# Expert gate and up weights loaded in 1 KB rows instead of 8 KB runs

## The chip, the cores and the metric

The kernel runs on one core of a Trainium2 chip. The metric is the device time of one execution in microseconds (us), lower is better; the times given are medians of several runs.

## What is computed

One inference step of a one-layer hybrid encoder over 512 prompt frames and 64 sample frames (576 tokens, width 1024, float32): two kinds of attention, an output projection, and then the part that this case is about, a mixture of 64 experts, of which each token uses 6. Cut to the core:

```python
def moe_ffn(h, p):                       # h: tokens x 1024
    ...                                  # comb: weight of each expert for each token, 6 of 64 are not zero
    g = jnp.einsum('td,edf->tef', h, p['w_gate'])     # w_gate: 64 x 1024 x 256
    u = jnp.einsum('td,edf->tef', h, p['w_up'])       # w_up:   64 x 1024 x 256
    a = jax.nn.silu(g) * u * comb[..., None]
    routed = jnp.einsum('tef,efd->td', a, p['w_down'])  # w_down: 64 x 256 x 1024
    shared = (jax.nn.silu(h @ p['w_sg']) * (h @ p['w_su'])) @ p['w_sd']
    return routed + shared
```

The contraction over the 1024 channels may be taken in any order, as long as the tokens' channels and the rows of the weights are paired alike.

## The kernel before

Everything sits in one on-chip buffer, `arena`, of 128 partitions. The kernel runs through attention and routing first. Routing gives each expert one or more work items of 64 token rows; there are 90 items for 64 experts here, so some experts have one item and others two or three. The normalized tokens (`HT`, channels on partitions) are turned back to rows and stored to a scratch tensor `h2_rows` in HBM, from which items gather their rows.

- **The rows.** TensorE transposes `HT` into two banks, ScalarE copies them to `H2S` (L1172 to L1174) and stores them (L1176). The copies put channel 8q + k at column 128k + q.
- **The expert loop on TensorE.** For each item `gate_up(j)` (L924 to L930) multiplies the 64 gathered rows, transposed in `HGT`, with gate and up weights, in 8 steps of k; `turn_in` (L921) transposes the rows of the next item; `down(before)` (L935) is the down projection of the item before; L950 transposes the activation. Before the first item of an expert TensorE waits for `exp_ld[j]`, that is for all three weights of that expert.
- **The loads.** SyncE's queue issues them. There are four buffers for gate and up (16 KB a partition each) and four for down (8 KB each). `refill` waits until the first item of expert e has done its gate and up step (`gu_done`, an expert's other items have no load), and then issues gate and up of expert e + 4 with `load_wide` (L338, L339); it then waits for a down step and issues down of expert e + 3 (L342):

```python
            for j in range(4):
                refill(j, j, j > 0)
            with sp.Fori(0, NE // 4 - 2) as g:
                for j in range(4):
                    refill(g * 4 + (j + 4), j, True)
```

  So the queue moves gate, up and down of one expert, 1 MB each, and then waits for TensorE again. An item whose expert is the same as the one before reads the buffers a second time.

  Each partition takes 8 rows of 256 floats of `w_gate[e]` that follow each other in HBM (`(p k) n`), one run of 8 KB.
- **Before the loop.** Four experts' gate and up are loaded as soon as the output projection is done (from 500 us), and four down weights once the rows of `h2_rows` are stored (L349, from 532 us).
- **Gathers and scatters.** GpSimd issues an indirect load of each item's rows (L512) and an indirect store of its results (L520), 128 half rows of 2 KB each.
- **The shared expert.** Its weights `w_sg` and `w_su` go into `WSG = GU[0]` with the rearrangement `kp`, `(k p) n`, 256 floats (1 KB) a row (L375, L376), at the loop's end.

Of the kernel before, what the change touches and what calls it, by code (L numbers as in the profile page):

```python
# [19 lines left out]
P = 128  # L20
D = 1024
KC = D // P
# [11 lines left out]
FE = 256  # L34
# [11 lines left out]
def build(nc, x_prompt, x_sample, cache_a_k, cache_a_v, cache_b_k, cache_b_v, c_prompt, c_sample, w_ada, b_ada,  # L46
# [3 lines left out]
    with ctx:  # L50
# [5 lines left out]
        bank = [ctx.enter_context(nc.psum_tensor(f"bank{i}", [P, 512], F32)) for i in range(8)]  # L56
        top = [0]

        def take(n):
            top[0] += n  # L60
            assert top[0] <= N_ARENA, top[0]
            return top[0] - n

        def at(base, *shape, dt=F32):
            n = 1
            for s in shape:
                n *= s
            v = arena[:, base:base + n]
            if dt != F32:
                v = v.bitcast(dt)  # L70
            if len(shape) == 2:
                v = v.rearrange("p (a b) -> p a b", b=shape[1])
            elif len(shape) == 3:
                v = v.rearrange("p (a b c) -> p a b c", b=shape[1], c=shape[2])
            return v
# [3 lines left out]
        a_ring = take(3 * 4096)  # L79
        a_att = take(KC * T * 2 + KC * PAST + NT * D + PT * D)  # L80
# [26 lines left out]
        H2S = at(a_tmp, NT, D)  # L107
        SA = at(a_tmp + 2048, 2, T)

        GU = [RING[0], RING[1], RING[2], at(a_att, KC, 512)]  # L110
        DN = [at(a_att + 4096 + 2048 * i, 2, D) for i in (3, 0, 1, 2)]
        gu_base = [a_ring + 4096 * i for i in range(3)] + [a_att]
        GUE = [at(b, 2, KC, FE) for b in gu_base]
        GE = [w[:, 0, :, :] for w in GUE]
        UE = [w[:, 1, :, :] for w in GUE]
        WSG, WSD = GU[0], DN[0]

        HG = [at(a_tmp + 512 * i, 512) for i in range(2)]
# [124 lines left out]
        lt_done, lt_evac, logit_done, sc_ready, h2t_done, h2_evac = map(sem, ("lt_done", "lt_evac", "logit_done", "sc_ready", "h2t_done", "h2_evac"))  # L243
# [4 lines left out]
        exp_ld = [sem(f"exp_ld{i}") for i in range(4)]  # L248
# [62 lines left out]
        def _(sp):  # L311
# [23 lines left out]
                for view, a, b in parts:  # L335
                    sp.dma_start(RING[g % 3][:, :, a:b], view).then_inc(ring_ld[g % 3], 16)
            def load_wide(e, j):
                sp.dma_start(GE[j], w_gate[0, bass.ds(e, 1)].rearrange("e (p k) n -> p (e k) n", k=KC)).then_inc(exp_ld[j], 16)  # L338
                sp.dma_start(UE[j], w_up[0, bass.ds(e, 1)].rearrange("e (p k) n -> p (e k) n", k=KC)).then_inc(exp_ld[j], 16)  # L339

            def load_down(e, j):
                sp.dma_start(DN[j], w_down[0, bass.ds(e, 1)].rearrange("e (f p) n -> p (e f) n", p=P)).then_inc(exp_ld[j], 16)  # L342
# [3 lines left out]
            for j in range(4):  # L346
                load_wide(j, j)
# [6 lines left out]
            def refill(e, j, down):  # L354

                first = sp.value_load(START[0:1, bass.ds(e + 1, 1)], min_val=1, max_val=NI)
                sp.wait_ge(gu_done, first)
                load_wide(e + 4, j)
                if down:
                    first = sp.value_load(START[0:1, bass.ds(e, 1)], min_val=1, max_val=NI)  # L360
                    sp.wait_ge(dn_done, first + 1)
                    load_down(e + 3, (j + 3) % 4)
# [20 lines left out]
            for t in range(NT):  # L383
# [4 lines left out]
                r = ROWS[t]  # L388
                rows = y_rows[t * P * YK:(t * P + r) * YK, :].rearrange("(p k) d -> p k d", k=YK)
                for k, part in YB[t]:  # L390
                    sp.dma_start(part[0:r], rows[:, k:k + part.shape[1], :]).then_inc(yb_ld[t], 16)
            for t in range(NT):
                sp.wait_ge(y_ready, t + 1)
                r = ROWS[t]
# [168 lines left out]
        def _(pe):  # L563
# [92 lines left out]
            for n in range(6):  # L656
                g = G_IN + n
                pe.wait_ge(ring_ld[g % 3], ring_count(g))
                w = RING[g % 3]
# [4 lines left out]
                for t in range(NT if n % 3 == 2 else 4):  # L664
# [9 lines left out]
                    else:  # L674
                        pe.wait_ge(before, base + (3 if t < 2 else 5))
                        r = ROWS[t]
# [15 lines left out]
            for j in range(PT):  # L692
                for a in range(2):
                    q = 2 * NT + 2 * j + a
                    pe.wait_ge(kb_evac, q - 1)
                    b = bank[5 + 2 * (q % 2)]
# [161 lines left out]
            w = [RING[(G_OUT + n) % 3] for n in range(2)]  # L858
# [31 lines left out]
            for t in range(NT):  # L890
                if t >= 2:
                    pe.wait_ge(h2_evac, t - 1)
                r = ROWS[t]
# [8 lines left out]
            for u in range(NT * TOPK):  # L902
                t, k = divmod(u, TOPK)
# [19 lines left out]

            def gate_up(j):  # L924
                for k in range(KC):
                    w = GUE[j][:, :, k, :]
                    for n in range(2):
                        last = pe.matmul(bank[0][n * SLOT:n * SLOT + SLOT, 0:2 * P].rearrange("p (g f) -> p g f", f=P), HGT[:, k % 4, k // 4, :],  # L928
                                         w[:, :, n * P:n * P + P], start=(k == 0), stop=(k == KC - 1))
                last.then_inc(gu_done, 1)  # L930
# [7 lines left out]
            def item(i, j, before):  # L938

                pe.wait_ge(hgt_ready, i + 1)  # L940
                gate_up(j)
                pe.wait_ge(hg_staged, i + 2)
                pe.sem_inc(pe_mark)
                turn_in()
                pe.wait_ge(ae_ready, i + 1)
                pe.wait_ge(yo_ready, i + 1)
                down(before)
                pe.wait_ge(ac_ready, i + 1)
                pe.sem_inc(pe_mark)
                pe.transpose(bank[2][:, 0:P], AC, IDENT).then_inc(at_done, 1)  # L950
# [5 lines left out]
            with pe.Fori(0, NE // 4) as g:  # L956
                e = g * 4
# [21 lines left out]
            for t in range(NT):  # L979
                if t == 4:  # L980
                    pe.wait_ge(acc_ready, 1)
                r = ROWS[t]
# [7 lines left out]
        def _(act):  # L990
            n = [0]
# [176 lines left out]
            for t in range(NT):  # L1168
                r = ROWS[t]
                b = 6 if t % 2 == 0 else 0  # L1170
                act.wait_ge(h2t_done, t + 1)
                rows = H2S[0:r, t, :].rearrange("p (k q) -> p k q", q=P)  # L1172
                act.copy(rows[:, :, 0:64], bank[b][0:r, :].rearrange("p (q k) -> p k q", k=KC))
                act.copy(rows[:, :, 64:P], bank[b + 1][0:r, :].rearrange("p (q k) -> p k q", k=KC)).then_inc(h2_evac, 1)  # L1174
                act.wait_ge(h2_evac, t + 1)
                act.dma_start(h2_rows[t * P:t * P + r, :], H2S[0:r, t, :]).then_inc(h2_stored, 16)  # L1176
            for s in range(2):
# [18 lines left out]
            with act.Fori(0, pairs) as g:  # L1196
                for x in range(2):
                    i = g * 2 + x
# [494 lines left out]
```

## Time and profile before

| | |
|---|---|
| median of 3 runs | 1272.03 us (1267.1 to 1273.0) |
| the profiled execution's own time | 1267.1 us |
| its span in the profile | 1265.3 us |
| expert loop, first to last gate and up step | about 565 to 1170 us |
| loads of the loop (experts 4 to 63) | 571 to 1154 us, 188.7 MB |
| TensorE busy | 1116.6 us, 88% of the span |
| mean granted TensorE clock | 0.942 |

The profile's views give microseconds from the start of the span. PE is TensorE's matmul, PEld its weight loads, DVE VectorE, ACT ScalarE, POOL GpSimd, SPq the queue of SyncE. A DMA share of 1.00 says that packets filled the 16 DMA engines for the whole stretch; as packets of an engine overlap a little, it can pass 1. A packet in these views is one contiguous run that a DMA engine moves.

### The profile page before, as it was taken

What the parts mean: (1) busy time and instruction counts of PE and PEld (TensorE: products, weight loads), DVE (VectorE), ACT (ScalarE), POOL (GpSimd) and SP (SyncE); (2) the same over time, 40 slices, a digit from 0 to 9 for tenths busy, and PEclk for the clock granted to TensorE, in tenths of its full rate; (3) what the DMA queues carried; (4) which work ended last, traced back from release to release, by engine and by line L of the source; (5) the groups of instructions that cost most, each with busy time, mean ns of one, the idle gap of its engine ahead of it and who ended that gap; (6) DMA issues with size and microseconds to landing.
All of it is one profiled execution on the core that took longest, in us unless ns stands there. A gap on an engine that the chain in (4) does not pass through costs nothing.

```text
span 1265.3 us, 19553 instructions
## 1 busy us (share of the span) xinstructions
PE 1116.6 (88%) x6570; PEld 650.9 (51%) x6571; DVE 391.4 (31%) x936; ACT 324.9 (26%) x708; POOL 306.6 (24%) x500
## 2 busy tenths in 40 slices
PE   3899999988999899469999889989999989999960
PEld 1676576455666644344555445544555445454730
DVE  2200010275464223542222222222222222222687
ACT  2100100287565201212222222222222222222111
POOL 1000100101222100053333333333333333333122
PEclk9799999989897899779999999999999999999995
DMA  9811231122540001827889999997889999798652
GB/s 323 294 67 67 82 126 67 63 80 78 189 167 34 1 1 59 336 90 282 311 326 417 415 410 411 405 408 294 315 340 388 408 413 397 292 413 318 281 176 75
DMA packets 80748, 304.18 MB, mean 240 GB/s; under 512 B 13206, under 2 KB 15320, under 8 KB 63496
## 3 DMA queue, kind: packets, MB, share of 16 engines
q1 hardware_dynamic: 63800, 268.26, 54.7%
q0 software_dynamic: 16256, 33.08, 7.0%
q10 hardware_dynamic: 656, 2.36, 0.5%
q8 instruction: 23, 0.38, 0.1%
q14 instruction: 13, 0.11, 0.0%
HBM read 290.26 MB, written 33.82 MB: 256 GB/s over the span
## 4 chain that ended last, share of the span: by engine, by line
PE 76%; DMA 10%; DVE 7%; ACT 2%; issue 2%; POOL 1%; SPq 0%; POOLq 0%; DVEq 0%; ACTq 0%
PE bank L928 23%; PE bank L935 12%; DMA arena<-in_w_down 8%; PE bank L620 6%; PE bank L621 6%; PE bank L679 4%; PE bank L866 4%; PE bank L921 4%; PE bank L790 2%; PE bank L605 2%; PE bank L950 1%; DVE arena L1627 1%; PE bank L613 1%; PE bank L817 1%; PE bank L766 1%
## 5 line engine op out<-in xcount | busy, mean ns | idle before, releaser
L928 PE MATMUL bank<-arena 128*64 128x256 f32 x2880 | 336.4, 387 | 31.2 <-DMA arena<-in_w_down 15.5
L928 PEld LDWEIGHTS bank<-arena 128*64 128x64 f32 x2880 | 206.6, 139 | 135.4 <-issue 45.7
L935 PE MATMUL bank<-arena 128*64 128x512 f32 x728 | 176.3, 605 | 0.6 <-DVE arena L1585 0.6
L1591 DVE TENSOR_TENSOR arena<-arena,bank 128x128 f32<-128x128 f32 x90 | 26.0, 288 | 349.8 <-ACT arena L1200 349.8
L512 POOL DMA_INDIRECT arena<-h_rows,arena x93 | 98.2, 1056 | 82.7 <-POOL arena L509 78.2
L520 POOL DMA_INDIRECT y_rows<-arena x91 | 93.2, 1024 | 86.0 <-POOL arena L517 81.3
L620 PE MATMUL bank<-arena 128*128 128x288 f32 x320 | 105.6, 413 | 2.2 <-DVE arena L1278 2.2
L621 PE MATMUL bank<-arena 128*128 128x288 f32 x320 | 105.3, 412 | 0.0
L1585 DVE COPY arena<-bank 128x512 f32<-128x512 f32 x91 | 63.0, 692 | 113.2 <-PE bank L935 113.2
L1200 ACT ACTIVATE arena<-bank 128x128 f32<-128x128 f32 x90 | 25.0, 278 | 235.9 <-PE bank L928 235.9
L1203 ACT COPY arena<-bank 128x128 f32<-128x128 f32 x90 | 23.9, 265 | 218.8 <-PE bank L950 218.8
L935 PEld LDWEIGHTS bank<-arena 128*64 128x64 f32 x728 | 44.2, 136 | 67.8 <-issue 67.0
L620 PEld LDWEIGHTS bank<-arena 128*128 128x128 f32 x320 | 61.6, 193 | 20.1 <-DVE arena L1278 2.4
L621 PEld LDWEIGHTS bank<-arena 128*128 128x128 f32 x320 | 61.8, 193 | 17.3
L517 POOL COPY arena<-arena 128x1 uint32 x91 | 16.5, 181 | 223.5 <-DVE arena L1585 223.5
L921 PE MATMUL bank<-arena 128*128 128x128 f32 x364 | 59.8, 287 | 3.1 <-ACT arena L1191 3.1
L1593 DVE COPY arena<-bank 128x512 f32<-128x512 f32 x90 | 62.3, 692 | 0.0
L1191 ACT COPY arena<-arena 128x512 f32<-128x512 f32 x92 | 57.2, 621 | 3.4 <-DMA arena<-h_rows,arena 3.4
L1200 ACT ACT_TABLE_LOAD x45 | 57.7, 1283 | 0.8
L921 PEld LDWEIGHTS bank<-arena 128*128 128x128 f32 x364 | 38.1, 140 | 37.9 <-issue 37.9
L679 PE MATMUL bank<-arena 128*128 128x512 f32 x128 | 55.9, 593 | 0.0
L431 POOL DMA_DIRECT2D out<-arena x2 | 1.8, 901 | 221.5 <-ACT arena L1044 130.3
(266 smaller groups left out, 1161.0 us busy)
## 6 DMA issues: line engine op xcount, KB each, us to landing
arena<-in_w_gate SPq DMA_DIRECT2D x64, 1024.0 KB
arena<-in_w_up SPq DMA_DIRECT2D x64, 1024.0 KB
arena<-in_w_down SPq DMA_DIRECT2D x64, 1024.0 KB
arena<-in_w_ada SPq DMA_DIRECT2D x12, 2048.0 KB, 7.9
arena<-in_w_in SPq DMA_DIRECT2D x6, 2048.0 KB, 10.1
arena<-y_rows SPq DMA_DIRECT2D x2, 3072.0 KB, 14.1
arena<-in_w_out SPq DMA_DIRECT2D x2, 2048.0 KB, 8.2
arena<-y_rows SPq DMA_DIRECT2D x2, 2048.0 KB, 16.2
```

Source lines behind the costliest of these rows:

```text
L512: pool.indirect_dma_start(HG[x], None, h2_halves, bass.IndirectOffsetOnAxis(ap=ICUR[:, x:x + 1], axis=0), bounds_check=2 * T - 1, oob_is_e ...
L520: pool.indirect_dma_start(y_halves, bass.IndirectOffsetOnAxis(ap=ICUR[:, 2 + x:3 + x], axis=0), YO[x], None, bounds_check=2 * T * YK - 1, ...
L620: pe.matmul(bank[a][:, 0:TH], lw, src[:, k, 0:TH], start=(k == 0), stop=(k == KC - 1))
L621: last = pe.matmul(bank[b][:, 0:TH], lw, src[:, k, TH:T], start=(k == 0), stop=(k == KC - 1))
L679: last = pe.matmul(bank[t][:, :], HT[:, k, t * P:t * P + P], w[:, k, :], start=(k == 0), stop=(k == KC - 1))
L921: last = pe.transpose(bank[1][:, c * P:c * P + P], HGS[:, c * P:c * P + P], IDENT)
L928: last = pe.matmul(bank[0][n * SLOT:n * SLOT + SLOT, 0:2 * P].rearrange("p (g f) -> p g f", f=P), HGT[:, k % 4, k // 4, :], w[:, :, n * P: ...
L935: last = pe.matmul(bank[3][n * SLOT:n * SLOT + SLOT, :], AE[:, f, :], DN[j][:, f, 512 * n:512 * n + 512], start=(f == 0), stop=(f == 1))
L1191: act.copy(HGS, HG[x]).then_inc(hg_staged, 1)
L1200: act.activation(SI, bank[0][:, 0:P], ACT.Silu).then_inc(silu_done, 1)
L1585: dve.tensor_copy(YO[x], bank[3][:, :]).then_inc(yo_ready, 1)
L1593: dve.tensor_copy(hgt, bank[1][:, :]).then_inc(hgt_ready, 1)
```

## The change

Partition p gets, for each k, row 128k + p of the expert's weights instead of row 8p + k, in the layout that the shared expert already uses: 8 runs of 1 KB for each partition and weight instead of one of 8 KB. Gate and up columns now lie side by side in one 512-column row of the buffer. TensorE reads them through a view of the same shape (two runs of 128 columns, now 256 columns apart instead of 2048). `H2S` keeps channels in natural order, so ScalarE's two copies read and write plain rows. Nothing is changed in the order of the work, the waits, the buffers or the bytes.

```diff
-        gu_base = [a_ring + 4096 * i for i in range(3)] + [a_att]
-        GUE = [at(b, 2, KC, FE) for b in gu_base]
-        GE = [w[:, 0, :, :] for w in GUE]
-        UE = [w[:, 1, :, :] for w in GUE]
         WSG, WSD = GU[0], DN[0]
...
             def load_wide(e, j):
-                sp.dma_start(GE[j], w_gate[0, bass.ds(e, 1)].rearrange("e (p k) n -> p (e k) n", k=KC)).then_inc(exp_ld[j], 16)
-                sp.dma_start(UE[j], w_up[0, bass.ds(e, 1)].rearrange("e (p k) n -> p (e k) n", k=KC)).then_inc(exp_ld[j], 16)
+                sp.dma_start(GU[j][:, :, 0:FE], w_gate[0, bass.ds(e, 1)].rearrange("e (k p) n -> p (e k) n", p=P)).then_inc(exp_ld[j], 16)
+                sp.dma_start(GU[j][:, :, FE:2 * FE], w_up[0, bass.ds(e, 1)].rearrange("e (k p) n -> p (e k) n", p=P)).then_inc(exp_ld[j], 16)
...
             def gate_up(j):
                 for k in range(KC):
-                    w = GUE[j][:, :, k, :]
+                    w = GU[j][:, k, :].rearrange("p (g f) -> p g f", f=FE)
...
-                rows = H2S[0:r, t, :].rearrange("p (k q) -> p k q", q=P)
-                act.copy(rows[:, :, 0:64], bank[b][0:r, :].rearrange("p (q k) -> p k q", k=KC))
-                act.copy(rows[:, :, 64:P], bank[b + 1][0:r, :].rearrange("p (q k) -> p k q", k=KC)).then_inc(h2_evac, 1)
+                act.copy(H2S[0:r, t, 0:512], bank[b][0:r, :])
+                act.copy(H2S[0:r, t, 512:D], bank[b + 1][0:r, :]).then_inc(h2_evac, 1)
```

## Rows read from the trace of the kernel before

**Rows 1.** The profile's page: busy time by engine, and the DMA packets by size.

```profile
PE 1116.6 (88%) x6570; PEld 650.9 (51%) x6571; DVE 391.4 (31%) x936; ACT 324.9 (26%) x708; POOL 306.6 (24%) x500
...
DMA packets 80748, 304.18 MB, mean 240 GB/s; under 512 B 13206, under 2 KB 15320, under 8 KB 63496
```

**Rows 2.** Windows of the loop: length, busy of each engine, clock, DMA share, GB/s.

```profile
570.00:661.00 91.00, 88.93 (x632) 46.18 (x630) 23.15 (x42) 23.83 (x49) 33.38 (x55) 1.00 0.79 306
661.00:844.00 183.00, 167.92 (x1178) 87.29 (x1174) 43.06 (x78) 44.25 (x91) 63.92 (x104) 0.99 1.01 411
844.00:960.00 116.00, 113.91 (x808) 59.08 (x806) 29.78 (x54) 30.65 (x63) 43.94 (x71) 1.00 0.86 332
960.00:1051.00 91.00, 84.96 (x591) 44.29 (x589) 21.52 (x39) 21.51 (x45) 32.31 (x54) 0.98 1.01 403
1051.00:1097.00 46.00, 45.13 (x323) 23.35 (x320) 11.59 (x21) 12.67 (x26) 17.21 (x28) 1.00 0.81 321
1097.00:1154.00 57.00, 53.59 (x373) 27.40 (x372) 14.90 (x27) 14.56 (x31) 20.91 (x34) 1.00 1.01 406
```

**Rows 3.** Waits, whole trace: us in total, times, longest.

```profile
SPq L338 <- PE bank L928: 402.0, 60, 31.9
...
PE bank L928 <- DMA arena<-in_w_down: 15.5, 10, 2.6
```

**Rows 4.** Timeline of TensorE: start, duration, instruction, idle before and its releaser.

```profile
629.28 0.66 PE L921 MATMUL bank<-arena 128*128 128x128 f32 x4
...
635.67 0.66 PE L921 MATMUL bank<-arena 128*128 128x128 f32 x4
...
719.75 3.67 PE L928 MATMUL bank<-arena 128*64 128x256 f32 x32 [1.84 <-DMA arena<-in_w_down]
...
728.62 5.36 PE L928 MATMUL bank<-arena 128*64 128x256 f32 x32 [2.47 <-DMA arena<-in_w_down]
...
734.49 1.94 PE L935 MATMUL bank<-arena 128*64 128x512 f32 x8
```

**Rows 5.** Instructions of L338, gate loads issued in 661:844, 960:1051 and 1097:1154.

```profile
L338 SPq DMA_DIRECT2D arena<-in_w_gate x21: 332/333/342, 662.0 to 829.5; - x21
...
L338 SPq DMA_DIRECT2D arena<-in_w_gate x11: 332/333/337, 961.0 to 1038.7; - x11
...
L338 SPq DMA_DIRECT2D arena<-in_w_gate x6: 333/333/336, 1097.0 to 1136.3; - x6
```

**Rows 6.** DMA view of 505:515, 537:541, 20:30, 1155:1159 and 1156:1158.

```profile
DMA packets 584, 4.27 MB, mean 427 GB/s; under 512 B 63, under 2 KB 63, under 8 KB 63
...
DMA packets 423, 1.67 MB, mean 417 GB/s; under 512 B 16, under 2 KB 16, under 8 KB 423
...
DMA packets 1923, 3.87 MB, mean 387 GB/s; under 512 B 32, under 2 KB 32, under 8 KB 1923
...
DMA packets 1237, 1.27 MB, mean 317 GB/s; under 512 B 25, under 2 KB 1228, under 8 KB 1237
...
DMA packets 581, 0.59 MB, mean 293 GB/s; under 512 B 8, under 2 KB 581, under 8 KB 581
```

**Rows 7.** The same view of 1154:1158, the first 4 us of the shared loads.

```profile
DMA packets 1030, 1.13 MB, mean 282 GB/s; under 512 B 38, under 2 KB 993, under 8 KB 1030
```

**Rows 8.** DMA queues in 570:1154: packets, MB, share of 16 engines.

```profile
q1 hardware_dynamic: 33603, 188.69, 80.7%
q0 software_dynamic: 13787, 27.35, 12.4%
```

**Rows 9.** Timeline: ScalarE's copy, the down preload, the loop's first transpose.

```profile
521.95 0.57 ACT L1173 COPY arena<-bank 128x512 f32<-128x512 f32 x1
...
531.89 2.09 SPq L342 DMA_DIRECT2D arena<-in_w_down  x4
...
562.35 0.79 PE L921 MATMUL bank<-arena 128*128 128x128 f32 x4 [3.10 <-ACT arena L1191]
```

**Rows 10.** Timeline of SyncE's queue at the shared loads.

```profile
1152.75 0.58 SPq L376 DMA_DIRECT2D arena<-in_w_shared_up  x1
1153.37 3.04 SPq L377 DMA_DIRECT2D arena<-in_w_shared_down  x1
```

## The prediction, made before the changed kernel was run

> **What bounds the kernel now.** I began with the page. TensorE is busy 88% of the span [rows 1], which looks like a kernel bound by TensorE, but one average says little here, since the change touches only the loads of the expert loop. So I read the loop in windows, cut where the DMA share changes [rows 2]. The reader is to see two kinds of stretch. In 661 to 844, 960 to 1051 and 1097 to 1154 us (331 us in all) the 16 DMA engines are full, share 1.01, at 403 to 411 GB/s. In 570 to 661, 844 to 960 and 1051 to 1097 (253 us) the share is 0.79, 0.86 and 0.81. TensorE is near its limit in both, since the two rates lie close together: an item costs TensorE 6.39 us, one L921 to the next [rows 4], and only an expert's first item calls for 3 MB. Where experts have one item each, the DMA engines can't keep up and the four buffers run down; where they have two or three, the buffers fill again.
>
> Next the waits, to see which side ends last. SyncE's queue waited 402 us for `gu_done` at L338, 60 times, so loads start when a buffer is free and none waits for the queue. TensorE waited for weights only 15.5 us in all, 10 times [rows 3]. The timeline shows what such a wait looks like: gate and up of an item start 1.84 and 2.47 us late, released by the down load [rows 4]. The buffers, about three experts deep, hide nearly the whole shortage, but they are used up: in the crowded stretches more DMA work can only come out as time.
>
> **What the change adds.** Bytes stay the same. Gate and up of an expert (2 MB) were 256 packets of 8 KB and become 2048 of 1 KB. The question is the price of a packet, and the trace has all sizes alone [rows 6]. I divide the engine time of a full window (16 engines times its length) by its packets:
> - 8 KB, 505 to 515: 160 us / 521 (584 less the 63 small ones) = 307 ns, 427 GB/s.
> - 4 KB, 537 to 541: 64 us / 423 = 151 ns.
> - 2 KB, 20 to 30: 160 / 1923 = 83.2 ns, 387 GB/s; a KB costs 41.6 ns where the 8 KB packets had 38.4.
> - 1 KB, the shared expert's gate and up, which have exactly the new layout: 1155 to 1159, 64 / 1237 = 51.7 ns, 317 GB/s; 1156 to 1158 alone 32 / 581 = 55.1 ns, 293 GB/s; and from the first microsecond on, 64 / 1030 = 62.1 ns [rows 7], which holds the start.
>
> From 8 KB to 2 KB the step fits a fixed 9 ns or so beside the bytes, and that alone would make 1 KB about 48 ns. The 1 KB rows lie above it. I take 51.7 ns, the longest window, with 46 to 56 as the bounds of the likely case: the low one because 2 MB is short and a long stream may overlap better, the high one from the 2 us window.
>
> An expert's loads then need:
> - before: gate and up 256 x 307 / 16 = 4.91 us, down 256 x 151 / 16 = 2.42 us;
> - after: gate and up 2048 x 51.7 / 16 = 6.62 us. Extra 1.71 us for each expert.
>
> Gathers and scatters (share 12.4% of 584 us [rows 8], 72 us) are not touched. In the crowded stretches 21 + 11 + 6 = 38 experts are loaded [rows 5]: 38 x 1.71 = 65 us. In the free ones 22 of the 60 [rows 3, 5]: 37.6 us, against a free share of 0.22 x 91 + 0.15 x 116 + 0.20 x 46 = 46.6 us [rows 2], so these are hidden, though in 844 to 960 (10 experts, 17.1 us against 17.4) with nothing left.
>
> Against the 65 us stands a credit. Each crowded stretch ends when an expert of two or three items comes, 12.8 us of TensorE or more for some 9 us of DMA work (4.91 + 2.42 + two items' gathers and scatters at 72/90 us each). TensorE then already leads by some 4 or 5 us, which it can lose before the end of the stretch moves. Three stretches, 5 us each as an estimate: 15 us. Sum: 65 - 15 = +50 us.
>
> **What costs nothing, and why.**
> - TensorE's view of the weights: the same 32 instructions, the same runs of 128 columns. They take 3.67 us for 32 x 256 columns, 0.45 ns a column, and L935's 8 x 512 plain columns 1.94 us, 0.47 ns [rows 4]. So the old distance between runs cost nothing that the new one could give back or add to; bound 0 to 0.1 us an item, at most 9 us, taken as 0.
> - ScalarE's ten copies take 0.57 us each in their permuted form [rows 9] before the change; a plain one could save or lose 0.1 us, 1 us in all, beside VectorE's routing chain, which ends later. Cover: 30 us until the first transpose at 562.35.
> - The preload of four experts: 4 x 6.62 = 26 us instead of 20, from 500 us on, so it ends at about 528 and meets the stores of `h2_rows`. The down loads are issued at 531.89 and the loop starts at 562.35, on a gathered item [rows 9], so 20 us of cover remain.
> - SyncE's queue will be held longer. With 2048 small packets ahead of it the shared down load took 3.04 us to issue [rows 10]. In the loop that delays only instructions that would join the same full queue behind those packets; if it let the engines run dry it would be rival 3.
> - TensorE's clock: after the wait of 2.47 us the next gate and up took 5.36 instead of 3.67 us [rows 4]. There will be more such waits. Each costs 1.7 us of TensorE in a stretch where DMA sets the pace, so nothing; if the cover is gone, in a free stretch, 1.7 us each.
>
> **The rivals.**
> 1. *The loop becomes DMA-bound in the crowded stretches* (my forecast), 46 to 56 ns a packet. At 46 ns: 5.89 us, 0.98 x 38 - 15 = +22. At 56 ns: 7.17 us, 2.26 x 38 = 86, plus 10 x 2.26 - 17.4 = 5 us that no longer fit into 844 to 960, less 15: +76. Chance 0.70.
> 2. *Not slower: 1 KB packets cost no more a byte than 2 KB ones.* At 41.6 ns gate and up take 5.32 us, extra 0.41 us, 38 x 0.41 = 16 us, which is the size of the credit, so about 1272 us, at most 1285. It decides below (15 + 6) / 38 = 0.55 us extra, that is up to 42.7 ns. For it speaks that the 1 KB windows are short, lie beside a scatter and a gather, and follow directly on the start of the queue. Against it speak all three of them [rows 6, 7]. The trend from 8 to 2 KB is mild, too. Chance 0.16, of which a third lies above the point of decision.
> 3. *Something beside the packets' own time limits short ones* (the making of the packets, or a held SyncE queue that restarts with gaps), as the first 4 us show: 62.1 ns [rows 7], 7.95 us, extra 3.04 us. 38 x 3.04 = 115, and the free stretches overflow by 22 x 3.04 - 46.6 = 20: less 15, +120 us, about 1390. Against it: the next microseconds are already better. Chance 0.14.
>
> The Trainium skill speaks for rival 2: "DMA: Bandwidth & Descriptors", section Specifications, has 512 B as the least transfer for line rate, and "Advanced Engine Details and Errata", Clock Domains, gives 42 to 43 ns for an unobstructed descriptor of 1 KB. By that price gate and up would take 5.4 us and the kernel, as an estimate, about 1275 to 1280 us. The trace doesn't agree so far: 51.7 to 62.1 ns for the same size [rows 6, 7], and I go by the trace.
>
> **How the numbers follow.** The sum is made against the profiled execution: 1267.1 + 50 = 1317. That execution was the fastest of the three runs, 5 us below their median of 1272.03, so a median would be 1322. I say 1320. The likeliest case alone spans 1272 + 22 to 1272 + 76, 1294 to 1348. Below it lies rival 2, above it rival 3; leaving out most of rival 3 and half of rival 2, the range is 1285 to 1350. A measurement of this kernel can tell about 0.5%, 6 us. Faster by more needs an effect that no row shows: 0.02. Within 0.5%: two thirds of rival 2, 0.10. Slower: 0.88.
>
> **What would show the steps right.** Under 2 KB there should be some 146,000 packets (15,320 + 131,072 [rows 1]). In the loop the DMA share should stay near 1 nearly throughout, at about 340 to 350 GB/s instead of 403 to 411 (3 MB an expert in 9.0 us, with gathers). The last gate load, at 1136.3 us before [rows 5], should be issued at about 1185. TensorE's wait for weights before L928 should rise from 15.5 us to some 50 or more, and its busy time by some us of halved clock. SyncE's 402 us at L338 should shrink. Item time and all that lies before 560 us and after the loop should stay. The forecast is wrong if a long stream of 1 KB packets runs near 45 ns, if the free stretches absorb less (the order of experts matters there), or if the wait shows up in the gathers instead, because short packets change how the two queues share an engine.

## The result, and the profile after

The changed kernel takes 1306.79 us (median of 4 runs, 1302.07 to 1310.03) against 1272.19 us before: a ratio of 1.0284, 95% interval 1.0254 to 1.0314. By the medians it is 35 us slower, by the ratio 36. The direction and the range held; I had said 1320 us.

The page of the changed kernel: busy time, packets, the chain of work that ended last, and the group of gate and up (its L924 is L928 of before):

```profile
span 1303.8 us, 19553 instructions
...
PE 1130.0 (87%) x6570; PEld 656.3 (50%) x6571; DVE 391.3 (30%) x936; ACT 324.9 (25%) x708; POOL 306.5 (24%) x500
...
DMA packets 195436, 304.18 MB, mean 233 GB/s; under 512 B 13206, under 2 KB 146392, under 8 KB 194568
...
PE 68%; DMA 12%; DVE 7%; SPq 7%; issue 2%; ACT 2%; POOL 1%; POOLq 0%; DVEq 0%; ACTq 0%
...
L924 PE MATMUL bank<-arena 128*64 128x256 f32 x2880 | 348.1, 397 | 55.4 <-DMA arena<-in_w_down 42.4
```

The instructions are the same in number and the bytes are the same, 304.18 MB. Only the packets went up, by 114,688, as counted ahead (146,392 under 2 KB) [rows 1].

Where the 35 us lie is best seen in windows of the loop, cut at the same experts' loads as before: length, busy time of each engine, clock, DMA share, GB/s.

```profile
572.00:664.00 92.00, 89.95 (x642) 46.74 (x638) 23.15 (x42) 23.84 (x49) 33.50 (x56) 1.00 0.88 302
664.00:866.00 202.00, 175.24 (x1175) 90.59 (x1172) 43.02 (x78) 44.30 (x92) 63.80 (x104) 0.95 1.07 370
866.00:983.00 117.00, 114.85 (x814) 59.59 (x814) 29.93 (x55) 30.89 (x64) 44.44 (x73) 1.00 0.97 333
983.00:1083.00 100.00, 87.06 (x586) 45.05 (x585) 21.39 (x40) 21.50 (x45) 31.86 (x53) 0.95 1.07 365
1083.00:1128.00 45.00, 44.13 (x314) 22.78 (x313) 11.53 (x21) 12.28 (x24) 17.16 (x28) 1.00 0.94 326
1128.00:1191.00 63.00, 55.24 (x373) 28.22 (x373) 14.21 (x27) 13.90 (x29) 20.73 (x33) 0.97 1.07 369
```

Against [rows 2] the three crowded stretches grew from 183 to 202, 91 to 100 and 57 to 63 us, 34 us in all by these rounded cuts. The three free ones stayed, 91, 116 and 46 then, 92, 117 and 45 now, while their DMA share rose from 0.79, 0.86 and 0.81 to 0.88, 0.97 and 0.94: there the extra work went into idle time. In the crowded ones the engines are full at 365 to 370 GB/s where it was 403 to 411.

The issues of the same loads on SyncE's queue tell it more exactly. Against before, the changed kernel is 2.4 us late when the first crowded stretch begins and 21.6 when it ends, 21.6 and 31.1 at the second, 31.1 and 38.6 at the third, where the shared expert's gate is issued (first before, then after):

```profile
1152.32 0.38 SPq L375 DMA_DIRECT2D arena<-in_w_shared_gate  x1
```

```profile
1190.88 0.38 SPq L371 DMA_DIRECT2D arena<-in_w_shared_gate  x1
```

That is 19, 10 and 7 us, 36 in all, and nothing in the free stretches. Outside the loop only 2.5 us came up, ahead of the preload, in code that the change doesn't touch.

TensorE's wait for weights, from its waits and its timeline:

```profile
PE bank L924 <- DMA arena<-in_w_down: 42.4, 19, 4.4
```

```profile
690.50 5.36 PE L924 MATMUL bank<-arena 128*64 128x256 f32 x32 [4.11 <-DMA arena<-in_w_down]
...
698.51 3.67 PE L924 MATMUL bank<-arena 128*64 128x256 f32 x32
...
719.62 3.67 PE L924 MATMUL bank<-arena 128*64 128x256 f32 x32 [1.94 <-DMA arena<-in_w_down]
...
729.54 5.09 PE L924 MATMUL bank<-arena 128*64 128x256 f32 x32 [3.52 <-DMA arena<-in_w_down]
...
738.95 3.67 PE L924 MATMUL bank<-arena 128*64 128x256 f32 x32 [1.61 <-DMA arena<-in_w_down]
...
1062.79 5.36 PE L924 MATMUL bank<-arena 128*64 128x256 f32 x32 [1.98 <-DMA arena<-in_w_down]
...
1153.89 3.67 PE L924 MATMUL bank<-arena 128*64 128x256 f32 x32 [2.92 <-DMA arena<-in_w_down]
```

19 waits of 42.4 us instead of 10 of 15.5 [rows 3], the longest 4.4 instead of 2.6. After the waits of 4.11 and 3.52 us a part of the group runs with a halved clock (granted 0.50 in 729.5 to 731.5 us), after those of 1.94 and 1.61 it doesn't (1.00). The length of the wait alone doesn't decide it: after 1.98 us the group took 5.36 us, after 2.92 us it took 3.67. The lower clock shows in the busy time of all groups, 348.1 us instead of 336.4.

What the long stream of 1 KB packets costs could be read in the preload, where nothing else moves, 506 to 516 us in the DMA view:

```profile
DMA packets 3498, 3.54 MB, mean 354 GB/s; under 512 B 53, under 2 KB 3497, under 8 KB 3497
...
q1 hardware_dynamic: 3497, 3.53, 109.3%
```

With the 53 small packets taken off, 160 us of engine time went to 3445 packets of 1 KB: 46.4 ns each, against the 51.7 that I had read from 4 us of the shared loads [rows 6]. The window 508 to 516 us alone gives 47.0. The share of 109% says that packets of an engine overlap by 9%.

### The profile page after: what moved, and what is told of

It reads as the page before. It is cut to its first block, busy times and chain, and to the rows that moved or that the text cites. A ratio compares the mean times of both kernels' runs of the same rounds, so it can differ in the third digit from the quotient of the medians.

```text
span 1303.8 us, 19553 instructions
## 1 busy us (share of the span) xinstructions
PE 1130.0 (87%) x6570; PEld 656.3 (50%) x6571; DVE 391.3 (30%) x936; ACT 324.9 (25%) x708; POOL 306.5 (24%) x500
## 2 busy tenths in 40 slices
DMA packets 195436, 304.18 MB, mean 233 GB/s; under 512 B 13206, under 2 KB 146392, under 8 KB 194568
## 4 chain that ended last, share of the span: by engine, by line
PE 68%; DMA 12%; DVE 7%; SPq 7%; issue 2%; ACT 2%; POOL 1%; POOLq 0%; DVEq 0%; ACTq 0%
PE bank L924 19%; DMA arena<-in_w_down 10%; PE bank L931 9%; PE bank L616 6%; PE bank L617 6%; SPq L335 4%; PE bank L675 4%; PE bank L862 4%; PE bank L917 3%; PE bank L786 2%; PE bank L601 2%; SPq L338 1%; DVE arena L1622 1%; PE bank L813 1%; PE bank L609 1%
## 5 line engine op out<-in xcount | busy, mean ns | idle before, releaser
L924 PE MATMUL bank<-arena 128*64 128x256 f32 x2880 | 348.1, 397 | 55.4 <-DMA arena<-in_w_down 42.4
L924 PEld LDWEIGHTS bank<-arena 128*64 128x64 f32 x2880 | 211.6, 142 | 166.2 <-issue 79.8
L508 POOL DMA_INDIRECT arena<-h_rows,arena x93 | 98.2, 1056 | 82.5 <-issue 49.8
L931 PEld LDWEIGHTS bank<-arena 128*64 128x64 f32 x728 | 44.2, 136 | 67.8 <-issue 67.0
L675 PE MATMUL bank<-arena 128*128 128x512 f32 x128 | 55.9, 592 | 0.0
L862 PE MATMUL bank<-arena 128*128 128x512 f32 x128 | 55.1, 592 | 0.0
```

The lines of the kernel that those rows point to most:

```text
L508: pool.indirect_dma_start(HG[x], None, h2_halves, bass.IndirectOffsetOnAxis(ap=ICUR[:, x:x + 1], axis=0), bounds_check=2 * T - 1, oob_is_e ...
L675: last = pe.matmul(bank[t][:, :], HT[:, k, t * P:t * P + P], w[:, k, :], start=(k == 0), stop=(k == KC - 1))
L862: last = pe.matmul(bank[WOB[t][n]][:, :], OT[:, k, t * P:t * P + P], w[n][:, k, :], start=(k == 0), stop=(k == KC - 1))
L931: last = pe.matmul(bank[3][n * SLOT:n * SLOT + SLOT, :], AE[:, f, :], DN[j][:, f, 512 * n:512 * n + 512], start=(f == 0), stop=(f == 1))
```

## The experiments

**Which part of the change costs.** Two kernels each take one half of the new layout, the buffer or the order in HBM; both leave runs of 1 KB.

```diff
# e1: the changed kernel, with the order in HBM of before (and its ScalarE copies)
-  GU[j][:, :, 0:FE], w_gate[...].rearrange("e (k p) n -> p (e k) n", p=P)
+  GU[j][:, :, 0:FE], w_gate[...].rearrange("e (p k) n -> p (e k) n", k=KC)
# e2: the kernel before, with the order in HBM (and the copies) of the change
-  GE[j], w_gate[...].rearrange("e (p k) n -> p (e k) n", k=KC)
+  GE[j], w_gate[...].rearrange("e (k p) n -> p (e k) n", p=P)
```

> The order in HBM is that of before again (partition p takes rows 8p to 8p+7, 8 KB that follow each other in HBM), but the buffer keeps the changed layout, gate and up side by side in 512-column rows, so every run in the buffer is 1 KB. If the length of the runs that a DMA engine moves sets the cost, this is as slow as the changed kernel, about 1307 us, with some 195,000 packets. If it is the order of the reads in HBM (rows of one partition 128 KB apart), it comes back to about 1272 us.

> The other half alone: the HBM order of the change, the buffers and TensorE's view of before. Packet length as the cause: 1307 us again. The buffer layout or TensorE's view of it as the cause: 1272 us.

e1 took 1309.39 us, ratio 1.0335 (1.0261 to 1.0408); e2 took 1310.33 us, 1.0308 (1.0215 to 1.0402). Either half alone costs all of it. So it is neither the 128 KB between a partition's rows in HBM nor the buffer layout nor TensorE's view, but the length of the runs, which both have. In the preload (508 to 516 us) a packet took 46.3 ns in e1, 47.1 in e2 and 47.0 in the changed kernel, and each shows the number of packets of the changed kernel, here on e1's page:

```profile
DMA packets 195436, 304.18 MB, mean 232 GB/s; under 512 B 13206, under 2 KB 146392, under 8 KB 194568
```

The scalar copies alone, e7:

```diff
-                rows = H2S[0:r, t, :].rearrange("p (k q) -> p k q", q=P)
-                act.copy(rows[:, :, 0:64], bank[b][0:r, :].rearrange("p (q k) -> p k q", k=KC))
+                act.copy(H2S[0:r, t, 0:512], bank[b][0:r, :])
...
```

> The kernel before with only ScalarE's two copies changed to plain rows (the channels of the gathered tokens are then paired with the wrong rows of gate and up, so the experts compute something else; routing and the work are the same). Expected 1272 us, no change: the copies take 0.57 us each and lie beside the routing. If the copies hold a part of the change, up to 3 us either way.

It took 1270.61 us, ratio 0.9996 (0.9955 to 1.0037): no change within the measurement.

**How the loss follows the length of the runs.** The buffers and view of before with 2 and 4 KB, and the changed kernel with 512 B (the diff is shortened: `w_gate[...]` stands for the expert's weights, `w_up` is treated alike, and e8 also reads its columns through another view):

```diff
# e3, e4: c = 2 or 4 rows of a partition follow each other; H2S is permuted to match
+  GE[j].rearrange("p (a c) n -> p a (c n)", c=2), w_gate[...].rearrange("e (a p c) n -> p (e a) (c n)", p=P, c=2)
# e8
+  for h in range(2):
+      GU[j].rearrange("p k (h g f) -> p k h g f", h=2, g=2)[:, :, h, 0, :], w_gate[..., h * P:h * P + P].rearrange("e (k p) n -> p (e k) n", p=P)
```

> The buffers and the view of before, with 2 KB runs (each partition takes two rows that follow each other, four times). At 83.2 ns a packet gate and up need 5.32 us an expert instead of 4.91. Theory with no credit (all extra DMA work of the 38 experts in the crowded stretches comes out as time): 38 x 0.41 = +16, about 1288 us. Theory of the prediction, with a credit of 5 us in each of three stretches: 1272 to 1276 us.

> The same with 4 KB runs. At 151 ns a packet gate and up need 4.83 us, no more than before: 1268 to 1274 us by both theories. If a fixed cost per packet also holds between 8 and 4 KB, some 8 ns x 256 / 16 = 0.13 us an expert more, +5 us, 1277 us.

> The changed kernel with 512 B runs: the columns of gate and up interleaved in the buffer in blocks of 128, so that TensorE reads 256 adjacent columns, each weight loaded by two DMAs. Fixed cost and bytes from 46.5 ns at 1 KB and 83.2 ns at 2 KB: 9.8 ns + 36.7 ns a KB, 28.2 ns at 512 B, 4096 x 28.2 / 16 = 7.2 us against 5.95. The 38 crowded experts lose another 38 x 1.27 = 48 us and the free stretches overflow by some 5: about 1355 to 1365 us. If short runs are limited by something that grows faster (the making of packets), above 1400 us. If TensorE's view mattered, the loss would be smaller by several us.

The preload gives each length alone. The DMA view of e4 and e3 (508 to 516 us) and of e8 (512 to 520), 128 us of engine time in each if the engines are full:

```profile
DMA packets 844, 3.27 MB, mean 409 GB/s; under 512 B 48, under 2 KB 48, under 8 KB 843
```

```profile
DMA packets 1545, 3.07 MB, mean 384 GB/s; under 512 B 48, under 2 KB 48, under 8 KB 1544
```

```profile
DMA packets 4493, 2.27 MB, mean 283 GB/s; under 512 B 65, under 2 KB 4493, under 8 KB 4493
```

Small packets (under 512 B) taken off, a packet costs 161, 85.5 and 28.9 ns. The third column is the DMA time of gate and up by this price, the fourth the extra time of the 38 experts of the crowded stretches. The loss over before is taken from the ratio, times 1269 to 1272 us:

| run | ns a packet | gate and up of an expert | extra x 38 experts | measured loss |
|---|---|---|---|---|
| 8 KB (before) | 307 | 4.91 us | | |
| 4 KB (e4, 1273.51 us, 1.0034, 0.9994 to 1.0073) | 161 | 5.15 us | 9 us | 4 us |
| 2 KB (e3, 1287.57 us, 1.0140, 1.0057 to 1.0223) | 85.5 | 5.47 us | 21 us | 18 us |
| 1 KB (the change, 1306.79 us, 1.0284, 1.0254 to 1.0314) | 46.4 | 5.94 us | 39 us | 36 us |
| 512 B (e8, 1345.02 us, 1.0628, 1.0559 to 1.0696) | 28.9 | 7.40 us | 95 us | 80 us |

The loss is the extra DMA work of the crowded experts, less 3 to 5 us, and less 15 at 512 B. e3 speaks against the credit: its 18 us lie at the 16 of "no credit", not at 0 to 4. The interval is wide, 7 to 28 us, and with the measured 85.5 ns the credit theory gives 21 - 15 = 6, so e3 only just excludes it. e8 came out 10 us below the low end of its expectation.

The preload's prices are a little too dear for the loop. e8's window wasn't full throughout (its DMA share falls to 0.7 in places), so 28.9 ns holds some idle time. The rate in the first crowded stretch avoids this. Here is the DMA view of e3 (700 to 820 us) and of e8 (700 to 850):

```profile
DMA packets 20058, 46.99 MB, mean 392 GB/s; under 512 B 1842, under 2 KB 1842, under 8 KB 20058
```

```profile
DMA packets 64611, 49.90 MB, mean 333 GB/s; under 512 B 2430, under 2 KB 59565, under 8 KB 64611
```

An expert brings 3.58 MB there, gathers and scatters included (183 us x 411 GB/s / 21 experts [rows 2, 5]). At 411, 392, 370 and 333 GB/s these take 8.71, 9.13, 9.68 and 10.75 us. For 38 experts that is an extra 16, 37 and 78 us at 2 KB, 1 KB and 512 B, and 18, 36 and 80 were measured. So e8 too lost what its full engines cost it in the crowded stretches. Worked back from these times, a packet of gate and up took an estimated 83, 46 and 27 ns in the loop. Whether the 256 adjacent columns that TensorE reads in e8 have a part in its time can't be told from this.

**Is it only DMA work that no longer fits?** The kernel before and the changed one, both with a lighter load: down refills of 128 KB instead of 1 MB, so that most of the down weights are left out.

```diff
+            def load_down_part(e, j):
+                sp.dma_start(DN[j][:, 0:1, 0:256], w_down[0, bass.ds(e, 1), 0:P, 0:256].rearrange("e p n -> p e n")).then_inc(exp_ld[j], 16)
...
-                    load_down(e + 3, (j + 3) % 4)
+                    load_down_part(e + 3, (j + 3) % 4)
```

> The kernel before with its down refills cut to 128 KB each (one run of 1 KB a partition; the down products of experts 4 to 63 then use mostly old weights, so that part of the result is left out). An expert's loads fall from 7.33 to about 5.3 us of DMA time, less than the 6.39 us of an item, and the loop is paced by TensorE everywhere: the wait before L928 for weights goes to about 0, and the time falls by those 15.5 us and the items run at full clock, about 1250 to 1258 us.

> The changed kernel with the same cut. Gate and up need 5.95 us by the packets seen in its preload (46.5 ns each), with the small down load 6.4 us and 0.8 for gathers and scatters: 7.2 us for a one-item expert of 6.5 us. If the whole loss is DMA work that no longer fits beside TensorE, this is within 10 us of its partner e5. If 1 KB rows cost something for each item by another way (TensorE reading the weights, clock, the held SyncE queue), the 35 us stay nearly whole.

e5 took 1252.32 us, ratio 0.9855 (0.9796 to 0.9915), and e6 1245.25 us, 0.9811 (0.9756 to 0.9865). With room on the DMA engines the 35 us are gone; e6 is even 7 us below e5, but their intervals overlap. The engines do work longer in e6, as the windows of e5 and then of e6 show (DMA share 0.86 and 1.00), and TensorE keeps its pace:

```profile
650.00:750.00 100.00, 96.70 (x687) 50.30 (x683) 24.83 (x45) 24.90 (x52) 37.62 (x62) 1.00 0.86 329
```

```profile
650.00:750.00 100.00, 96.94 (x689) 50.61 (x687) 24.83 (x45) 25.09 (x53) 38.07 (x62) 1.00 1.00 328
```

The pages' gate and up groups, first e5, then e6:

```profile
L931 PE MATMUL bank<-arena 128*64 128x256 f32 x2880 | 333.1, 384 | 16.9 <-issue 13.3
```

```profile
L927 PE MATMUL bank<-arena 128*64 128x256 f32 x2880 | 333.3, 384 | 17.1 <-issue 15.0
```

No wait for weights in either, the same busy time within 0.2 us. That settles TensorE's view of the weights as free. A held queue of SyncE it settles only in part. In e6 the queue was still held at times, and no wait came of it,

```profile
718.12 2.20 SPq L335 DMA_DIRECT2D arena<-in_w_up  x1
...
721.06 2.85 SPq L341 DMA_DIRECT2D arena<-in_w_down  x1
```

but an up load took more than 1 us to issue for 9 of the 60 experts, where it was 46 of them in the changed kernel.

**Does TensorE's time count in the crowded stretches?** Six more transposes for each expert in the changed kernel:

```diff
+                    for x in range(6):
+                        pe.transpose(bank[7][:, 0:P], IDENT, IDENT)
                     pe.wait_ge(exp_ld[j], (g + 1) * 48)
```

> The changed kernel with six more transposes on TensorE (about 1 us, into a bank that nobody reads) ahead of the wait for the weights of each of the 64 experts, 64 us of added TensorE work. Theory: DMA sets the pace in the crowded stretches, where 38 of the experts lie, and TensorE's added work takes the place of its waits (and so would the halved clock, whatever it adds there): only the other 26 count, about 1307 + 26 = 1333 us. Rival: TensorE's time counts everywhere, the halved clock with it: 1307 + 64 = 1371 us.

1315.09 us, ratio to before 1.0347 (1.0297 to 1.0397): some 8 us more than the changed kernel's 1.0284, for added transposes that are busy 55 us in its profile (the intervals overlap, so 8 is rough; the two profiled executions differ by 16). That is far from the 64 of the rival, and also below the 26 that I gave. The same gate issues, of the changed kernel and then of e11, at both ends of the first crowded stretch:

```profile
664.48 0.38 SPq L334 DMA_DIRECT2D arena<-in_w_gate  x1
...
866.11 0.37 SPq L334 DMA_DIRECT2D arena<-in_w_gate  x1
```

```profile
669.35 0.38 SPq L334 DMA_DIRECT2D arena<-in_w_gate  x1
...
870.41 0.37 SPq L334 DMA_DIRECT2D arena<-in_w_gate  x1
```

This stretch takes 201.6 us in one and 201.1 in the other. The three crowded stretches together became 1 us shorter, although 38 of the 64 experts lie in them; the free ones became 12 us longer. Another 4 us came up behind the last loads. So TensorE's time counts outside the crowded stretches alone. The added transposes took 0.86 us for each expert (55 / 64) and not 1, which makes 22 us of the 26; the median's 8 lies still lower, and why stays open. The waits of e11, and its gate and up group:

```profile
PE bank L924 <- DMA arena<-in_w_down: 26.5, 15, 3.2
```

```profile
L924 PE MATMUL bank<-arena 128*64 128x256 f32 x2880 | 339.2, 389 | 26.7 <-DMA arena<-in_w_down 26.5
```

Idle time before L924 fell from 55.4 to 26.7 us, and the group's busy time from 348.1 to 339.2: with shorter waits the clock is halved less often. Of the 55 us, 29 took the place of idle time and 9 that of the lower clock. The 17 that are left are about the 16 by which the profiled execution is longer.

**Lead in the buffers.** The wait that ends the idle time is for down, always. In the queue, down of expert e stands behind gate and up of e + 1, so an item waits for weights that it needs only an item later. Both kernels with a semaphore `dn_ld` of its own for down (the diff is shortened; the fourth down weight of the preload also comes in two halves, so that the counts match):

```diff
-                sp.dma_start(DN[j], w_down[...]).then_inc(exp_ld[j], 16)
+                sp.dma_start(DN[j], w_down[...]).then_inc(dn_ld[j], 16)
...
-                    pe.wait_ge(exp_ld[j], (g + 1) * 48)
+                    pe.wait_ge(exp_ld[j], (g + 1) * 32)
...
                 pe.wait_ge(yo_ready, i + 1)
+                pe.wait_ge(dn_ld[before], loaded)
                 down(before)
...
```

> The kernel before, with a semaphore of its own for the down weights: an item waits for gate and up before it starts, and for down only ahead of the first down projection that reads it, one item later. In the queue, down of an expert comes behind gate and up of the next one, so until now an item could not start before the next expert's gate and up were there too. Theory: a crowded stretch is a fixed amount of DMA work, and a lead in the buffers counts once in each; this adds some 8 us of lead to each of the three, more than the 15.5 us of waits in all: the waits go to about 0 and the time falls by 12 to 18 us, to about 1255. Rival: only the rate of the DMA engines counts, less than 5 us.

> The changed kernel with the same split. Theory: three stretches, each with up to 8.8 us more lead (5.95 + 2.42 us of loads that an item no longer waits for), 1307 - 26 = about 1281 us; the gap to its partner e9 stays about as large, 25 to 35 us. Rival, rate alone: about 1305 us.

e9 took 1253.66 us, ratio 0.9871 (0.9835 to 0.9907): 17 us faster than before, and the best version of this study. e10 took 1283.02 us, 1.0097 (1.0063 to 1.0130): 24 us won, 29 still between the two. The waits of e9, then of e10:

```profile
PE bank L938 <- DMA arena<-in_w_down: 1.1, 1, 1.1
PE bank L931 <- DMA arena<-in_w_up: 0.9, 1, 0.9
```

```profile
PE bank L927 <- DMA arena<-in_w_up: 19.8, 10, 3.5
...
PE bank L934 <- DMA arena<-in_w_down: 6.4, 5, 1.8
```

In e9 the 15.5 us are gone. In e10 the larger wait that remains is for up, the load that an item does need at once.

## Why the prediction was right or wrong

- *What bounds the kernel, and that extra DMA work comes out only in the crowded stretches*: right. They grew by 36 us, the free ones by nothing, and e5 and e6 show that without the shortage the loss is gone. Of the three rivals the first held.
- *The price of a 1 KB packet*: mis-sized. I took 51.7 ns and 1.71 us more an expert, and it was 46.4 ns and 1.03 us, 0.4 ns above the low bound. This term fell from 65 to 39 us. The 4 us window stood right behind the start of the queue. The fit of a fixed cost to the 2 and 8 KB rows was nearer than the direct window of the very same layout; by the numbers that I took, 83.2 and 307 ns, it even gives 45.9 ns and not the 48 that I wrote.
- *The 4 and 2 KB rows*: misread. I took the small packets off for 8 KB only. Taken off everywhere, [rows 6] give 157 ns for 4 KB (I had 151), 84.6 for 2 KB (83.2) and 52.8 for 1 KB (51.7), and the fit 47.5. So 4 KB was not as cheap a KB as 8 KB, and a down load took 2.5 us and not 2.42; the forecast hardly depends on it, since down doesn't change.
- *The credit of 15 us for the lead in the buffers*: mis-sized, the other way. The crowded stretches need 21, 11 and 6 x 1.03 = 22, 11 and 6 us and grew by 19, 10 and 7: 3 us less in all, and by the rates in the loop nothing is left for a credit. The likely reason is that TensorE had no lead to lose in the kernel before, whose 15.5 us of waits fall into these stretches; I had counted the lead that it wins at their end, where it helps only the free stretch that follows and has room anyway. Lead counts once in each stretch when it is new: that fits e9 and e10, which came out as forecast on this ground. The two errors, -26 and +12 us, left 36 us where I had summed 50. That they had opposite signs was luck; with the price alone put right the sum would have been 24 us.
- *The free stretches hide their 22 experts*: right, 22 x 1.03 = 23 us against 46.6, and their DMA share rose instead of their length.
- *TensorE's view, ScalarE's copies, the preload*: nothing, as said (e2, e5 with e6, e7). The preload's last up load was issued at 517.5 us, and the loop started 2.4 us later than before, about the 2.5 us by which everything was late ahead of the change.
- *SyncE's queue held longer*: nothing shows a cost, but no run takes the hold alone away. Down now takes about 3 us to issue, and up 4:

```profile
719.99 1.00 SPq L334 DMA_DIRECT2D arena<-in_w_gate  x1
721.09 4.63 SPq L335 DMA_DIRECT2D arena<-in_w_up  x1
726.45 2.89 SPq L338 DMA_DIRECT2D arena<-in_w_down  x1
```

  and its waits at that line fell from 402.0 [rows 3] to

```profile
SPq L334 <- PE bank L924: 159.5, 25, 31.8
```

  The page's chain gives the queue 7% of the span. Since the engines were full all the while in the crowded stretches (share 1.07), an earlier issue would have found no free engine; that is an argument from the share.
- *TensorE's clock costs nothing*: it added 11.7 us of busy time to gate and up (348.1 against 336.4), which stood in the place of a wait. e11 shows that TensorE's time doesn't count in the crowded stretches; the lower clock wasn't tested by itself.
- *What I said would show the steps*: the packets came as counted. What hangs on the price came out smaller: the crowded stretches ran at 365 to 370 GB/s and not at 340 to 350, the wait rose to 42.4 us and not to 50 or more, and the last gate load was issued at 1173.1 us and not at about 1185. One of my signs of being wrong, a long stream of 1 KB packets near 45 ns, nearly came true at 46.4. The wait didn't move into the gathers: GpSimd's idle time before them was 82.7 us and is 82.5.
- *Rival 2 and the Trainium skill.* By the Trainium skill, "Advanced Engine Details and Errata", Clock Domains, a descriptor of 1 KB that nothing obstructs takes 42 to 43 ns. The preload's 46.4 ns lies between that and what I took, and the point of decision, 42.7 ns, was not reached. The Trainium skill, "DMA: Bandwidth & Descriptors", Specifications, has 512 B as the least transfer for line rate. The preloads here don't agree: 512 B packets moved 283 GB/s, 1 KB 354, 2 KB 384, 4 KB 409 and 8 KB 427.

## What to carry to other kernels

When two engines run at nearly the same rate, the average share of either says little. Cut the loop where the DMA share changes, count the transfers in the full stretches, and multiply by what a transfer gets dearer; the rest hides in the free ones. A price per packet wants a window of a long stream, not the first microseconds after a start, and two lengths fitted by a fixed cost are a good check. Once the engines are full, look at which weights a wait really needs: waiting for down one item later won 17 us, half of what the shorter runs lost.

## What the runs showed of the hardware

In the preloads a packet took 307, 161, 85.5, 46.4 and 28.9 ns at 8, 4, 2, 1 and 0.5 KB, roughly 10 ns beside 37 ns for each KB. At 1 KB the price was the same whether the short run stands on the HBM side, on the buffer side or on both (e2, e1, the change). By the packets 8 KB runs are still cheaper than 4 KB ones (4.91 against 5.15 us for gate and up of an expert), but the 4 us that e4 lost were within the measurement.

SyncE's queue took two 1 MB loads of 1 KB packets at once. The third load of the preload was held 1.47 us and each of the next five 2.9 to 3.9 us, about the time in which the engines move 1 MB (3.0 us at 354 GB/s):

```profile
503.62 1.47 SPq L334 DMA_DIRECT2D arena<-in_w_gate  x1
505.14 3.12 SPq L335 DMA_DIRECT2D arena<-in_w_up  x1
```

In 8 KB packets each of the eight loads had been issued in 0.35 to 0.77 us.
